# Row preparation of the second sequence inside the first output projection: one item per four output tiles, in one burst or spread over the tiles

### What is the reference?

```python
def encoder_layer(h, norm_w, w_in, q_norm_a, k_norm_a, q_norm_b, k_norm_b, rpb, w_out, rope_tabs):
    B, N, _ = h.shape
    u = rms_norm(h, norm_w) @ w_in.astype(h.dtype)
    qa, ka, va, za, qb, kb, vb, zb = jnp.split(u, split_points(), axis=-1)
    ...
    ya = global_gqa(qa, ka, va) * jax.nn.silu(za)
    ...
    yb = neighbourhood_attention(qb, kb, vb, rpb) * jax.nn.silu(zb)
    y = jnp.concatenate([ya, yb], axis=-1) @ w_out.astype(h.dtype)
    return h + y
```

### What was edited?

A step of `norms` for the second sequence is now a single output tile, and an item takes four of them: `load` at the first tick of the item, `sq` 4 ticks later, `sc` 6, `tr` and the first half of the eviction 8, and the second half 9 ticks later. The generator is advanced after every tile. The eviction of one item's transposed rows is two instructions of 8 blocks of 128 columns, and the second of them alone signals. The work done is the same. The prompt's own `norms` keeps its order and its whole evictions.

```diff
--- before.py
+++ after.py
@@ -114,6 +114,11 @@
             it["pair"] = P.num("pair") % 2
             P.add("tr", it, xtr=1)
             it["xtr"] = P.get("xtr")
+
+    def trev_a(it):
+        if it.get("src"):
+            P.add("trev", {**it, "chunks": (0, 8)})
+            it["chunks"] = (8, 16)
 
     def trev(it):
         if it.get("src"):
@@ -326,10 +331,14 @@
         yield from pipe(items, [(4, ev), (4, yst), (0, xres), (3, pj)])
 
 
-    def norms(seq):
+    def norms(seq, ticks=1):
         slots = list(range(seq["slots"])) + ([META] if seq["tag"] == "p" else [])
         items = [{"src": (seq["tag"], s), "slot": s, "pfree": marks["aproj"]} for s in slots]
-        yield from pipe(items, [(0, load), (3, tr), (3, trev), (2, sc), (1, sq)])
+        if ticks == 1:
+            yield from pipe(items, [(0, load), (3, tr), (3, trev), (2, sc), (1, sq)])
+        else:
+            spread = [it if n == 0 else {} for it in items for n in range(ticks)]
+            yield from pipe(spread, [(8, tr), (8, trev_a), (9, trev), (6, sc), (4, sq), (0, load)])
 
     for seq in SEQS:
         p = seq["tag"] == "p"
@@ -367,12 +376,11 @@
         aattn(seq)
         if seq["tag"] == "p":
             P.add("wkv", {}, dwk=16)
-            gen = norms(SEQS[1])
+            gen = norms(SEQS[1], 4)
         else:
             gen = iter(())
-        for i, _ in enumerate(outproj(seq)):
-            if i % 4 == 3:
-                next(gen, None)
+        for _ in outproj(seq):
+            next(gen, None)
         for _ in gen:
             pass
         marks["out"] = P.get("proj")
@@ -752,9 +760,12 @@
                         dv.wait_ge("proj", s["pfree"])
                         DVE.tensor_copy(out=xnT[:, s["slot"], :, :].rearrange("p c t -> p (c t)"), in_=pair_bf(s["pair"])).then_inc(pr, 1)
                     else:
-                        dv.wait_ge("proj", s["pfree"])
-                        DVE.tensor_tensor(out=xnT[:, s["slot"], :, :], in0=pair_bf(s["pair"]).rearrange("p (c t) -> p c t", c=16),
-                                          in1=normw[:, :].unsqueeze(2).broadcast_to([128, 16, 128]), op=ALU.mult).then_inc(pr, 1)
+                        c0, c1 = s.get("chunks", (0, 16))
+                        dv.wait_ge("proj", s.get("pfree", 0))
+                        ins = DVE.tensor_tensor(out=xnT[:, s["slot"], c0:c1, :], in0=pair_bf(s["pair"]).rearrange("p (c t) -> p c t", c=16)[:, c0:c1, :],
+                                                in1=normw[:, c0:c1].unsqueeze(2).broadcast_to([128, c1 - c0, 128]), op=ALU.mult)
+                        if c1 == 16:
+                            ins.then_inc(pr, 1)
                 elif kind == "ones_b":
                     if s["hp"] < 2:
                         dv.wait_ge("pv", s["pv_at"])
```

### What does the profiler show before the change?

The page is one execution under the profiler, slowest core; times in us unless marked ns, Lnnn a source line. Parts: engine busy times, 40 slices in busy tenths (PEclk is TensorE's granted clock), DMA queues, the critical chain, the costliest instruction groups (busy, mean ns, idle before and its releaser), DMA issues.

```text
span 2458.6 us, 58570 instructions; the slowest of 8 cores (2444.8 to 2458.6 us)
## 1 busy us (share of the span) xinstructions
PE 2236.2 (91%) x20964; PEld 1645.3 (67%) x20964; DVE 1021.3 (42%) x2265; ACT 1470.8 (60%) x3245; POOL 458.1 (19%) x713
## 2 busy tenths in 40 slices
PE   4799999799998999999999997799998998999999
PEld 3687888555554785555555565688877755775588
DVE  4555555587777710000000013434555466502222
ACT  3453454588886529999999962125345464459800
POOL 0000000167777710000000000000000057600000
PEclk9999999899999999999999998999999999999999
DMA  7563341567675333333343328742212131110056
GB/s 202 140 112 61 67 85 36 179 219 248 236 249 168 62 70 69 70 70 70 70 78 71 61 52 258 224 139 72 72 53 69 57 114 61 70 52 2 6 181 193
DMA packets 77340, 268.40 MB, mean 109 GB/s; under 512 B 8960, under 2 KB 54272, under 8 KB 54400
## 3 DMA queue, kind: packets, MB, share of 16 engines
q0 software_dynamic: 12336, 117.48, 22.1%
q1 hardware_dynamic: 46288, 130.38, 16.2%
q10 hardware_dynamic: 18432, 16.79, 2.0%
HBM read 324.42 MB, written 50.33 MB: 152 GB/s over the span
## 4 chain that ended last, share of the span: by engine, by line
PE 66%; DMA 11%; DVE 8%; issue 6%; ACT 6%; POOL 1%; DVEq 1%; SPq 0%; ACTq 0%; POOLq 0%
PE psB L895 18%; PE psA L895 17%; PE psB L945 15%; PE psA L932 11%; DMA xf<-xall 5%; ACT xb L636 3%; DVE xb L714 2%; PE psA L870 2%; DMA xf<-xloc_p 2%; DMA y<-ysb 2%; DMA xres<-xloc_p 1%; PE psA L909 1%; PE psB L902 1%; DMA ws<-w_grp 1%; PE psA L921 1%
## 5 line engine op out<-in xcount | busy, mean ns | idle before, releaser
L681 ACT ACTIVATE PT<-psA,negc 128x1024 bf16<-128x1024 f32 x640 | 649.6, 1186 | 5.6 <-PE psA L932 3.3
L945 PEld LDWEIGHTS psB<-VAE,PT 128*128 128x128 bf16 (+1 forms) x5248 | 314.3, 97 | 275.2 <-issue 253.3
L895 PE MATMUL psA<-ws,xnT 128*128 128x256 bf16 x3584 | 434.6, 275 | 2.2 <-issue 0.5
L895 PE MATMUL psB<-ws,xnT 128*128 128x256 bf16 x3584 | 430.4, 273 | 2.5 <-DMA ws<-w_grp 2.2
L945 PE MATMUL psB<-VAE,PT 128*128 128x129 bf16 (+1 forms) x5248 | 405.6, 219 | 19.8 <-DVE OE L839 12.6
L932 PE MATMUL psA<-QTA,KAT 128*128 128x512 bf16 (+1 forms) x1312 | 392.6, 379 | 0.6 <-ACT OGA L666 0.6
L895 PEld LDWEIGHTS psA<-ws,xnT 128*128 128x128 bf16 x3584 | 345.3, 99 | 51.3 <-issue 9.2
L895 PEld LDWEIGHTS psB<-ws,xnT 128*128 128x128 bf16 x3584 | 343.3, 98 | 43.8 <-issue 3.9
L839 DVE COPY OE<-psB 128x516 f32<-128x516 f32 x32 | 22.3, 696 | 705.4 <-PE psB L945 705.4
L653 ACT ACTIVATE junk<-wk 128x128 bf16<-128x128 f32 x612 | 184.0, 301 | 199.4 <-DVE wk L768 190.7
L636 ACT ACTIVATE xb<-xf 128x2048 bf16<-128x2048 f32 x94 | 179.6, 1910 | 166.7 <-DMA xf<-xloc_s 41.8
(11 more groups left out here) (96 smaller groups left out, 2561.8 us busy)
## 6 DMA issues: line engine op xcount, KB each, us to landing
xf<-xall SPq DMA_DIRECT2D x64, 1024.0 KB, 5.3
ws<-wbf POOLq DMA_DIRECT2D x39, 1024.0 KB, 5.2
wbf<-w_grp POOLq DMA_DIRECT2D x32, 1024.0 KB, 8.1
ws<-w_grp POOLq DMA_DIRECT2D x25, 1024.0 KB, 8.6
y<-ysb ACTq DMA_DIRECT2D x128, 128.0 KB, 5.0
xf<-xloc_p SPq DMA_DIRECT2D x14, 1024.0 KB, 6.4
xf<-xloc_s SPq DMA_DIRECT2D x10, 1024.0 KB, 7.3
rope<-rope_p SPq DMA_DIRECT2D x65, 128.0 KB, 5.3
```

What stands on the lines that cost most here:

```text
L681: ACTE.activation(out=PT[p][:].rearrange("p (a n) -> p a n", a=2), in_=psA[:, 2 * pr:2 * pr + 2, :], func=ACT.Exp, bias=negc[:, 0:1]).then ...
L895: ins = PE.matmul(proj_bank(pu)[:, 0:n], lhsT=lhs, rhs=w[:, c, :], start=(c == 0), stop=(c == 15))
L945: ins = PE.matmul(pso(j), lhsT=pt[:m, i * 512 + j * 128:i * 512 + (j + 1) * 128], rhs=VAE[:m, vpos(s, c), g, 0:129], start=(s["u"] == 0 an ...
```

### How fast was the old version?

| | |
|---|---|
| median of 3 runs | 2461.15 us |
| the profiled execution: its own time, its span | 2459.66 us, 2458.6 us |
| busy share of the span | PE 91%, DVE 42%, ACT 60%, POOL 19% |
| first output projection: first matmul, last eviction | 1464.84 us, 1624.7 us |
| scaling `xb<-xf` on VectorE, eviction `xnT<-psA` on VectorE, `ysb` eviction | 1.28 us, 2.29 us, 0.42 us each |
| 16 transposes on TensorE, 16 matmuls of an output tile | 1.06 us, 2 x 1.04 us modelled (tiles start 1.74 us apart) |
| `xf<-xloc_s`, 1 MB each, issue to landing in this stage | 6.0 / 7.3 / 17.6 us (min / median / max) |
| `y<-ysb` and `xres<-xloc_p`, 128 KB each, issue to landing in this stage | median 6.0 and 6.4 us |

### Did it help?

New time over old: 0.9957, so close to no change.

The kernel after the change took 2448.3 us against 2461.71 us (medians of 26 runs each). In some runs of either kernel the cores of one die ran at a lower granted clock and the time was over 2500 us; without these the medians are 2448.0 and 2460.5 us, 12.5 us apart, and the ratio is 0.9957, with a 95% interval of 0.9942 to 0.9971, so the change gives 7.1 to 14.3 us of 2461 us, 10.6 us in the middle. The profiled execution took 2443.69 us, 16.0 us less than the one before; it is one of the shorter ones. Its mean over the eight cores was 155.6 us before (154.1 to 158.2) and is 142.0 us after (138.4 to 144.8).

A forecast was written before the change was run, and what follows sets the result against it. TensorE sets the pace in the first output projection and starves once per item behind VectorE's row work. Ten waits give back 21 us, less 6 us for full DMA engines, so 15 us: 2446 us, range 2439 to 2454.

The forecast's parts named there:

- the ten waits: First output projection: VectorE's back-to-back eviction and scaling idle TensorE 2.32 us per item; the change gives back 10 x 2.1 = 21 us.
- The residue per item: First output projection: half eviction, tile eviction and handover just miss the 1.74 us tick, leaving 0.2 us wait per item.
- DMA pacing: First output projection: full DMA engines pace part of the items, nearer 8.7 to 9 us each; 6 us taken off.
- a scaling whose load comes late: First output projection: loads land later, blocking VectorE in a scaling whose load has 6 ticks instead of 8.
- the 8.0 us wait there: Start of the first output projection: the wait for a late ysb store, at DMA share 0.97, stays 8.0 us.
- The way to the other side: First output projection: late loads and three more stalls of the four ysb buffers eat the gain, 2464 us; slower 0.04.

### Why was the prediction right, and where its sum was off?

The forecast was 2446 us in a range of 2439 to 2454 us; the kernel took 2448.3 us.

**The main cause.** Before the change VectorE ran the 2.29 us eviction of an item's transposed rows and the 1.28 us scaling of the next one in one go, so both PSUM banks of the output projection stood full and TensorE idled 2.32 us per item. On the slowest core eight of the ten waits had this size; one was 3.44 us, with a late residual, and the last 1.13 us, as no scaling stood behind that eviction any more; together they made 23.1 us. After the change no piece is longer than 1.28 us and a tile's 0.42 us eviction stands between any two. TensorE's waits for tile evictions in the stage fell from 30.2 to 15.7 us and the stage from 155.6 to 142.0 us (means of the eight cores). With transposes, both halves and scaling put back into one tick, and the loads left where the change puts them, the wait was 2.39 us again and the stage 161.4 us long; with the loads three tiles later as well, 157.0 us. The forecast, that these ten waits go, had the cause right.

**The residue per item.** The forecast left 0.2 us of wait per item, since half an eviction, a tile's eviction and the handover come out just above the 1.74 us of a tile. With transfers out of the way (loads cut to an eighth) two successive tiles around the first half started 1.97 us apart, 0.2 us over. With the eviction whole the wait was 1.13 us and the stage 3.8 us longer. This term was right. The two parts of the change do not add: halves in one burst gave 157.0 us, no gain against 155.6 us; the spread with a whole eviction gave 145.8 us; both gave 142.0 us.

**DMA pacing.** The forecast took 6 us off for full DMA engines. From the 8th to the 51st tile eviction, where all the items lie but the first one's transposes and eviction, the stage took 91.9 us, and 86.0 us with loads of an eighth, which makes 5.9 us; eight tiles with two items took 17.8 us on average (tiles 9 to 40), 8.9 us per item, where 8.7 to 9 us had been said. Right in kind and size there. The path was in part another: the forecast had VectorE blocked in a scaling whose load comes late, and VectorE of the slowest core waited 0.5 us for a scaling's input in the whole stage; it waited in tile evictions, for stores (14.3 us before, 23.3 us after, means of the eight cores over the whole stage) and for residuals (2.1 and 6.7 us). That the cause is DMA and not ScalarE, which also holds stores in its queue, was shown by shortening the squares on ScalarE from 1.91 to 0.42 us: the stage stayed at 142.1 us.

**The start of the stage was mis-sized.** The forecast said that the 8.0 us wait there stays, and so put the start at no change. The single wait did shrink (to 6.6 us, mainly as the first item's transposes now run within it), but a second one of 2.8 us followed it, and the time from the first to the eighth eviction grew from 21.5 to 25.6 us. There the 2 MB key and value weights, written in 17 to 18 us, and the other transfers hold the DMA share at 0.97, and the change puts the second row load into the SyncE queue at 1466.85 us, before the residuals of the next tiles, where the kernel before had it at 1473.08 us, behind four of them. The SyncE queue before the change, and then after it:

```profile
1467.42 5.56 SPq L553 DMA_DIRECT2D xres<-xloc_p  x4
1473.08 0.62 SPq L533 DMA_DIRECT2D xf<-xloc_s  x1
```
```profile
1466.85 0.47 SPq L541 DMA_DIRECT2D xf<-xloc_s  x1
1468.15 14.09 SPq L561 DMA_DIRECT2D xres<-xloc_p  x4
```

The timeline after, on VectorE, shows the late residual:

```profile
1481.41 0.42 DVE L787 TENSOR_TENSOR ysb<-psB,xres 128x256 f32<-128x256 f32 x1 [9.84 <-DMA y<-ysb]
1481.75 1.21 DVE L765 TENSOR_TENSOR xnT<-psA,normw 128x1024 bf16<-128x1024 bf16 x1
1487.69 0.42 DVE L787 TENSOR_TENSOR ysb<-psA,xres 128x256 f32<-128x256 f32 x1 [4.72 <-DMA xres<-xloc_p]
```

With loads of an eighth the eight evictions took 21.2 us, so the bytes of the row loads do it. With the row work of the change started three tiles later they took 21.8 us, so it is the early ones.

**The sum.** The forecast's terms for the items made 21 less 6, 15 us, and nothing for the rest of the stage. The middle, from the 8th to the 51st eviction, gave 18.8 us (110.7 to 91.9 us), more than that; the start took back 4.1 us and the end 1.0 us, which leaves the stage 13.6 us shorter. So the total lies near the forecast because two misses of opposite sign met, and that is luck. What the middle gave beyond 15 us is in part the first item's transposes (1.06 us), which moved into the wait at the start, and in part that a burst cost more than its bracket: the two tiles around it started 4.23 us apart (1533.31 and 1537.54 us), 2.3 us more than the 1.97 us without it, where the forecast had 2.1 us. The rest, about 1 us, is open. The end is as long with loads of an eighth (24.2 us against 24.4 us, and 23.4 us before), so the row loads are not its cause; what is wasn't tried. The measured ratio, 0.9957, comes to 10.6 us (7.1 to 14.3); the forecast's 15 us lies just above that interval. The way to the other side, stalls of the ring of four `ysb` buffers, came in small: VectorE's longer waits for stores were there, and the stage was still 13.6 us shorter.

The Trainium skill, DMA: Bandwidth & Descriptors, section "Issuing engines are not separate DMA queues", says that transfers started from the scalar, sync or gpsimd queue run on the same 16 DMA engines and interleave. The traces agree: when only the row loads, which SyncE starts, were cut to an eighth, the stores of unchanged size that ScalarE starts landed in 4.7 us in place of 7.0 us (medians, 1490 to 1570 us):

```profile
y<-ysb ACTq DMA_DIRECT2D x37, 128.0 KB, 7.0
```
```profile
y<-ysb ACTq DMA_DIRECT2D x40, 128.0 KB, 4.7
```

The first line is the kernel after the change, the second the one with small loads, in the DMA view of the same 80 us.

### What carries over to other kernels?

When side work on VectorE is woven into a stage whose tiles it also evicts, from two PSUM banks, look at the longest stretch between two evictions and not at the total: VectorE was as busy after the change as before. Here tiles took 1.74 us; 2.29 + 1.28 us in one go cost TensorE 2.32 us, 2.29 us alone 1.13 us, and pieces of at most 1.28 us about 0.2 us. Spread the steps first and cut the longest one second; cutting without spreading gave nothing here. Then look at what the faster pace asks of DMA, from the bytes per period, and keep the first loads away from a stretch that is already full. And when two kernels are compared block by block, cut at points that the moved work doesn't hold back: here a border put more than 1 us of an item into the first block.

### What did the runs show of the hardware that I had not expected?

A wait at the start of the stage was paid a second time, by the clock. After it TensorE's granted clock was low (0.50, which is 1.2 GHz, from 1480 to 1484 us, after TensorE had stood idle since 1475.4 us), and eight matmuls took 1.87 us in place of 1.04 us. The kernel before paid this too, after its wait of 8.0 us: eight matmuls took 1.86 us there and the granted clock was 0.70 and 0.79 in the same first two windows, so the change did not bring it. Windows of the kernel after (us, busy us of the engines, granted clock, DMA share, GB/s) and the tile that ended the wait:

```profile
1475.00:1485.00 10.00, 3.38 (x22) 2.36 (x20) 1.55 (x2) 0.00 (x0) 0.00 (x0) 0.67 0.97 290
1485.00:1495.00 10.00, 7.16 (x50) 5.44 (x49) 3.93 (x6) 2.50 (x4) 0.53 (x1) 0.82 0.88 274
1495.00:1505.00 10.00, 9.94 (x108) 8.88 (x106) 5.63 (x8) 2.50 (x4) 0.00 (x0) 1.00 0.95 308
```
```profile
1481.98 1.87 PE L906 MATMUL psB<-ws,OTA 128*128 128x256 bf16 x8 [6.62 <-DVE ysb L787]
```

And a 128 KB store is late well before the engines are at 1.0: at a share of 0.91 over 80 us its median landing was 7.0 us, as long as the four tiles that a ring of four buffers covers (4 x 1.74 us), and at 0.71 it was 4.7 us. The share alone does not give the time: the kernel before had 6.7 us at 0.80, with the row loads whole.
